# First feed-forward with seven block products for eight, its modulation columns on TensorE, and two down-panel buffers

## What was changed

The first feed-forward takes the second one's form: two halves of two blocks, phases of 5 and 6 pairs, seven products for eight, with all four down parts in that form. Its first pair is plain. Its w1, w3 and w2 are then loaded once for each half. The columns of modulation vectors 3 to 8 are made by one-column matmuls from bf16 panels, and `col_step` goes. The paired squares of its norms become single ones. In both feed-forwards the down panels get two buffers of their own, and the next phase's first two panels are asked for during the last two pairs of an up phase rather than during the down phase.

```diff
-Map = namedtuple("Map", "raw s g sil s5 w2 w2s")
-MAP2 = Map([96 * KB, 104 * KB, 178 * KB], [162 * KB, 170 * KB], 112 * KB, 154 * KB, 158 * KB, 186 * KB, 192 * KB)
+Map = namedtuple("Map", "raw s g sil s5 w")
+MAP1 = Map([138 * KB, 160 * KB, 152 * KB], [168 * KB, 182 * KB], 96 * KB, 190 * KB, 194 * KB, [176 * KB, 146 * KB])
+MAP2 = Map([96 * KB, 104 * KB, 178 * KB], [162 * KB, 170 * KB], 112 * KB, 154 * KB, 158 * KB, [186 * KB, 192 * KB])
...
-        self.wada_d = dram("w_ada", [12, 128, 2048])
-        self.wadaT_d = dram("w_adaT", [48, 128, 1024])
-        self.crep_d = dram("c_rep", [128, 1024])
-        self.w1_d = [dram("w1_ffn1", [11, 128, 2048])]
-        self.w3_d = [dram("w3_ffn1", [11, 128, 2048])]
-        self.w13_d = [None, dram("w13_ffn2", [11, 128, 4096])]
-        self.w2q_d = [None, [dram("w2q0_ffn2", [4, 128, 512 * 5]), dram("w2q1_ffn2", [4, 128, 512 * 6])]]
-        self.w2_d = [dram("w2_ffn1", [DFF, D]), dram("w2_ffn2", [DFF, D])]
+        self.wada_d = dram("w_ada", [72, 128, 1024])
+        self.w13_d = [dram("w13_ffn1", [11, 128, 4096]), dram("w13_ffn2", [11, 128, 4096])]
+        self.w2q_d = [[dram("w2q%d_ffn%d" % (ph, l + 1), [4, 128, 512 * N_PAIRS[ph]]) for ph in range(2)] for l in range(2)]
+        self.w2_d = dram("w2_ffn2", [DFF, D])
...
+    def column(self, col, off):
+        c = self.chip
+        w3 = c.bf(off, 1024).rearrange("p (k f) -> p k f", f=128)
+        for kc in range(8):
+            ins = self.mm(c.ps[:, 6, col:col + 1], w3[:, kc, :], c.scB[:, kc:kc + 1], kc == 0, kc == 7)
+        return ins
+
+    def ada_col(self, m, k, off):
+
+        if k == 0:
+            self.bank(6, ("mod", m, 0))
+        self.wait_ge(("adac", m, k), ("sc",))
+        ins = self.column(m * 8 + k, off)
+        self.then_inc(ins, "pe_ada", ("adax", m, k), *[("ada", m, k // 2)] * (k % 2))
...
-    def col_step(self, m, k, off, junk):
-        c = self.chip
-        col = m * 8 + k
-        self.wait_ge(("col", m, k), ("cF",), junk)
-        ins = self.h.scalar_tensor_tensor(out=c.f32(SPARE + 8 * KB, 1024), in0=c.f32(off, 1024), scalar=1.0, in1=c.f32(SQ, 1024), op0=ALU.mult,
-                                          op1=ALU.mult, accum_out=c.colF[:, col - 24:col - 23])
-        self.then_inc(ins, "dve_ada", ("cs", m, k))
...
+        first = [(11, 0, 0, 0, 2), (21, 1, 0, 1, 3), (12, 0, 1, 4, 5)]
...
+                u.first_mm(p0, part, j, f, blk, ba, bb)
+            for e in ((1,) if j < 2 else (2, 3, 4)):
+                u.t_sum(0, 0, t, e, j % 2, None)
+        p1 = self.up_of(0, 0, 0, 1, t)
+        for j in (1, 2):
+            u.s_sum(p1, j, ("stats", 1))
+        for part, f, blk, ba, bb in first:
+            self.first_evict(p0, part, ba, bb)
+        for j in range(4):
+            u.first_mm(p0, 22, j, 1, 1, 0, 2)
+        for j in (3, 4):
+            u.s_sum(p1, j, ("stats", 1))
+        self.first_evict(p0, 22, 0, 2)
+        for j in (3, 1, 2, 4):
+            u.g_sum(p0, j)
+        self.y_by = [("silu", p0[:3], 22), ("silu", p0[:3], 21)]
...
+        self.w_free = [(("stats", 1),), ()]
+        mods = [(m, j) for m in (2, 3, 4, 5) for j in range(4)]
+        self.later(None, self.panels(mods, [(32 + 4 * i) * KB for i in range(8)], [("h", 1, 7)] * 4 + [("h", 0, 7)] * 4))
+        u.load_w13(self.up_of(0, 0, 0, 3, t), ("first", p0[:3], 22, 1))
         for i in range(8):
+            u.load_ada(*mods[i], (32 + 4 * i) * KB, ("h", 1, 7) if i < 4 else ("h", 0, 7))
+        self.pace = [(1, 1)] * 5
+        self.up_phase(0, 0, 0, t, 1)
+        self.slow = True
+        self.down_phase(0, 0, 0, t)
+        self.pace = [(0, 0)] + [(2, 2)] * 5
+        self.later(None, self.half_squares([2, 3], (2, 3), (7, 6)))
+        last = self.up_phase(0, 0, 1, t)
+        self.drain()
+        nids = {2: 2, 3: 3}
+        self.nid = 4
+        self.later(None, self.next_half(0, nids, (2, 3), (7, 6), last, GM1, 0, lambda kc: (("gm1", kc // 2), ("mod", 0, kc // 2))))
+        self.slow = False
+        self.down_phase(0, 0, 1, t)
+        self.drain()
+        for blk in t:
+            u.spill(blk)
+        t = (2, 3)
+        self.nid = 8
+        tiles = [(m, k) for m in (6, 7, 8) for k in range(8)]
+        offs = [MAP1.g + 5 * G_TILE + 2 * i * KB for i in range(3)]
+        self.later(None, self.half_squares([4], (0,), (7,)))
+        self.later(None, self.col_tiles(tiles, offs))
+        self.later(None, self.half_squares([5], (1,), (6,)))
+        self.pace = [(2, 1)] * 5
+        self.up_phase(0, 1, 0, t)
+        self.slow = True
+        self.down_phase(0, 1, 0, t)
+        self.pace = [(2, 2)] * 6
+        self.g_by[5] = ("adax", 8, 7)
+        last = self.up_phase(0, 1, 1, t)
+        self.drain()
+        u.hb = [0, 1, 2, 3]
+        gmm = lambda kc: (("der", 4), ("mod", 3, kc // 2))
+        self.later(None, self.next_half(0, {0: 4, 1: 5}, (0, 1), (7, 6), last, GMM, 3, gmm, False))
+        self.last_squares = {2: 6, 3: 7}
+        u.sqs[6], u.sqs[7] = (HT + 16 * KB, 8), (HT + 24 * KB, 8)
+        self.slow = False
+        self.last_up = last
+        self.down_phase(0, 1, 1, t)
+        self.last_squares = {}
+        self.drain()
+        u.load_at(O_WV, 4096, u.chip.wv_d, ("wv",), ("spill", 0), ("tmp", 4, 3))
...
+    def panels(self, mods, offs, freed):
+        u = self.u
+        for n, (m, j) in enumerate(mods):
+            off = offs[n % 8]
+            u.ada_mm(m, j, off, ("adap", m, j), j == 0, ("mod", m, 0))
+            if n + 8 < len(mods):
+                u.load_ada(*mods[n + 8], off, ("ada", m, j))
+            if j == 3:
+                u.ada_add(m, 0, 4, ("ada", m, 3))
+                if m in (2, 4):
+                    u.derive(m)
+                if m in (4, 5):
+                    u.load_x(m - 2, "sp", ("ada", m, 3))
+            yield True
+
+    def col_tiles(self, tiles, offs):
+        u = self.u
+        for n in range(len(offs)):
+            u.load_col(*tiles[n], offs[n], ("prod2", (0, 0, 1, 3), 4))
+        for n, (m, k) in enumerate(tiles):
+            off = offs[n % len(offs)]
+            u.ada_col(m, k, off)
+            if n + len(offs) < len(tiles):
+                u.load_col(*tiles[n + len(offs)], off, ("adax", m, k))
+            if k == 7:
+                u.ada_add(m, 0, 4, ("ada", m, 3))
+                if m in (7, 8):
+                    u.derive(m)
+            yield True
+
+    def half_squares(self, nids, blks, banks):
+        u = self.u
+        for nid, blk, b in zip(nids, blks, banks):
+            u.sqs[nid] = (198 * KB, 2)
+            for kc in range(8):
+                u.square(nid, blk, kc, ("statg", nid, kc - 2) if kc > 1 else ("stats", nid - 1))
+                if kc:
+                    u.stats(nid, b, kc - 1, 1, 7)
+                yield True
+            u.stats(nid, b, 7, 1, 7)
...
     def quad_of(self, l, hf, ph, q, t):
-        n = N_PAIRS[ph]
-        raw = (self.mp.w2, self.raws[(n - 3) % 3], self.raws[(n - 2) % 3], self.raws[(n - 1) % 3])[q]
-        return Quad(l, hf, ph, q, n, raw, self.sums[(n - 2) % 2] if q % 2 else self.mp.w2s, self.mp, t)
+        n, w = N_PAIRS[ph], self.mp.w
+        raw = (w[0], w[1], self.raws[(n - 3) % 3], w[0])[q]
+        return Quad(l, hf, ph, q, n, raw, self.sums[(n - 2 + q) % 2], self.mp, t)
...
-                self.summing, more = self.first_quads(l, hf, ph, t), 2
-            self.up_pair(p, i, more)
-            key = p[:3]
...
-            elif self.w2_tail:
-                for e in {n - 3: range(6, 10), n - 2: range(10, 12)}.get(i, ()):
+            if self.w2_tail:
+                for e in {0: (0, 1), 1: (2, 3), 2: (4, 5), n - 3: range(6, 10), n - 2: range(10, 12)}.get(i, ()):
                     u.load_w2t(e, self.w2_tail[e], ("prod", key, 4, 1))
             else:
-                u.load_w2q(self.quad_of(l, hf, ph, i + 4 - n, t), ("prod", key, 4, 1))
+                if i == first:
+                    for q in range(2):
+                        u.load_w2q(self.quad_of(l, hf, ph, q, t), *self.w_free[q])
+                if i == n - 3:
+                    u.load_w2q(self.quad_of(l, hf, ph, 2, t), ("prod", key, 4, 1))
+                if i >= n - 2:
+                    self.load_next(l, hf, ph, t, i + 2 - n, ("prod", key, 4, 1))
+        return key
+
+    def load_next(self, l, hf, ph, t, i, after):
+
+        u, n = self.u, N_PAIRS[ph]
+        raw = self.raws[(n - 2 + i) % 3]
+        if (l, hf, ph) == (0, 1, 1):
             if i == 0:
-                if self.w2_tail:
-                    for e in range(6):
-                        u.load_w2t(e, self.w2_tail[e], *self.w2_free, *self.w2s_free)
-                else:
-                    u.load_w2q(self.quad_of(l, hf, ph, 0, t), *self.w2_free)
-        return key
-
-    def up_pair(self, p, i, more):
+                for e in range(4):
+                    u.load_at(O_WQK + e * 2 * KB, 1024, u.chip.wqk_d[e], ("wqk", e), after)
+            return
+        nt = t if ph == 0 else {(2, 3): (0, 1), (0, 1): (2, 3)}[t]
```

(222 more changed lines are left out.)

260 lines of the change are left out of this document (62 added, 198 removed).

## The computation

```python
def ada_mod(cvec, w, b):                       # 9 vectors of 1024: shift, scale, gate for 3 sub-layers
    return (silu(cvec) @ w + b).reshape(B, 9, 1024)

def swiglu(h, w1, w3, w2):                     # w1, w3: 1024 x 2816; w2: 2816 x 1024
    return (silu(h @ w1) * (h @ w3)) @ w2

def block(x, mods, ...):
    m = lambda i: mods[:, i, None, :]
    h = rmsnorm(x, norm_ffn1) * (1.0 + m(1)) + m(0)
    x = x + 0.5 * m(2) * swiglu(h, w1_ffn1, w3_ffn1, w2_ffn1)
    h = rmsnorm(x, norm_mix) * (1.0 + m(4)) + m(3)
    mix, s_f, s_b = mixer(h, ...)              # gated linear attention and a short convolution
    x = x + m(5) * mix
    h = rmsnorm(x, norm_ffn2) * (1.0 + m(7)) + m(6)
    x = x + 0.5 * m(8) * swiglu(h, w1_ffn2, w3_ffn2, w2_ffn2)
    return x, s_f, s_b
```

## The kernel as it stood

| | |
|---|---|
| median of 3 runs | 1233.11 us |
| profiled execution, its own time | 1234.65 us |
| its span, slowest core (others 1220.2 to 1231.1 us) | 1233.1 us |
| TensorE matmul busy | 1172.7 us (95%), 6068 instructions |
| VectorE busy | 749.9 us (61%) |
| ScalarE busy | 481.7 us (39%) |
| GpSimd busy | 166.9 us (14%) |
| DMA, mean | 98 GB/s of 121.45 MB |

### One profiled run, no edit

How to read it: one execution, slowest core, us unless ns; L and a number is a source line. 1 busy time by engine, 2 the same in 40 slices (tenths; PEclk the granted TensorE clock), 3 DMA queues, 4 the chain that set the end, 5 groups by cost and what they waited for, 6 DMA issues and landing times.

```text
span 1233.1 us, 18985 instructions; the slowest of 8 cores (1220.2 to 1233.1 us)
## 1 busy us (share of the span) xinstructions
PE 1172.7 (95%) x6068; PEld 541.3 (44%) x6068; DVE 749.9 (61%) x1228; ACT 481.7 (39%) x814; POOL 166.9 (14%) x276
## 2 busy tenths in 40 slices
PE   3799999999999999999999999999999999979897
PEld 0344444444444444444444444444444444434345
DVE  3233258255564256776488867677778887777535
ACT  5245100111100144677656445443245555234323
POOL 3102000100002000340445222000000000001100
PEclk9899999999999999999999999999999999989899
DMA  9995835857545311010522364052563263279403
GB/s 211 165 241 98 144 86 154 137 154 184 142 101 94 64 69 69 1 23 14 89 41 55 93 129 78 8 104 44 103 128 56 56 124 61 42 168 174 96 4 137
DMA packets 38975, 121.45 MB, mean 98 GB/s; under 512 B 4448, under 2 KB 11104, under 8 KB 33888
## 3 DMA queue, kind: packets, MB, share of 16 engines
q0 software_dynamic: 19296, 71.02, 34.8%
q1 hardware_dynamic: 19584, 49.23, 12.8%
HBM read 172.36 MB, written 14.68 MB: 152 GB/s over the span
## 4 chain that ended last, share of the span: by engine, by line
PE 85%; DMA 8%; DVE 3%; issue 2%; ACT 1%; POOL 1%; DVEq 0%; ACTq 0%; POOLq 0%
PE ps L275 84%; DMA sb_arena<-w_ffn 4%; DMA sb_arena<-w_ada 4%; DVE sb_arena L782 2%; DVE sb_arena L779 1%; ACT sb_arena L594 1%; POOL sb_arena L1091 1%; PE ps L473 0%; DVE ps L782 0%; ACT ps L594 0%; DVEq L238 0%; POOL sb_arena L1192 0%; POOL sb_arena L1153 0%; DVEq L2088 0%; ACTq L238 0%
## 5 line engine op out<-in xcount | busy, mean ns | idle before, releaser
L275 PE MATMUL ps<-sb_arena 128*128 128x512 bf16 (+3 forms) x5648 | 1128.5, 363 | 28.0 <-DVE ps L782 13.6
L275 PEld LDWEIGHTS ps<-sb_arena 128*128 128x128 bf16 (+2 forms) x5648 | 516.1, 98 | 632.5 <-issue 71.9
L594 ACT ACTIVATE sb_arena<-ps 128x512 f32<-128x512 f32 (+1 forms) x341 | 198.4, 598 | 398.5 <-PE ps L275 393.2
L782 DVE TENSOR_TENSOR sb_arena<-sb_arena,ps 128x512 bf16<-128x512 f32 (+1 forms) x192 | 130.0, 686 | 202.4 <-PE ps L275 175.8
L782 DVE TENSOR_TENSOR sb_arena<-sb_arena 128x1024 bf16<-128x1024 bf16 (+5 forms) x346 | 211.1, 632 | 63.7 <-ACT sb_arena L594 34.5
L779 DVE SCALAR_TENSOR_TENSOR sb_arena<-ps,sb_der,sb_arena 128x512 f32<-128x512 f32 (+1 forms) x192 | 139.3, 727 | 83.5 <-PE ps L275 75.0
L594 ACT ACTIVATE sb_arena<-sb_arena 128x512 bf16<-128x512 f32 (+3 forms) x194 | 122.7, 662 | 87.6 <-DVE sb_arena L779 73.5
L594 ACT ACTIVATE ps<-ps 128x512 f32<-128x512 f32 x112 | 65.2, 582 | 140.2 <-PE ps L275 133.5
L1091 POOL DMA_DIRECT2D sb_arena<-w_ffn x78 | 41.5, 547 | 577.2 <-PE ps L275 425.6
L782 DVE TENSOR_TENSOR ps<-ps,sb_arena 128x512 f32<-128x512 f32 x88 | 60.8, 698 | 37.9 <-PE ps L275 23.8
L1153 POOL TENSOR_SCALAR sb_arena<-sb_arena,sb_der,sb_modT 128x512 bf16<-128x512 f32 x40 | 41.7, 1046 | 200.1 <-DVE sb_arena L782 200.1
(11 more groups left out here) (53 smaller groups left out, 196.8 us busy)
## 6 DMA issues: line engine op xcount, KB each, us to landing
sb_arena<-w_adaT SPq DMA_DIRECT2D x48, 512.0 KB, 4.4
sb_arena<-w_ffn POOLq DMA_DIRECT2D x22, 1024.0 KB, 10.5
sb_arena<-w_ffn POOLq DMA_DIRECT2D x22, 512.0 KB, 13.0
sb_arena<-w_ffn POOLq DMA_DIRECT2D x34, 256.0 KB, 16.4
sb_arena<-w_ada POOLq DMA_DIRECT2D x12, 512.0 KB, 33.9
y<-sb_arena SPq DMA_DIRECT2D x24, 256.0 KB, 7.8
sb_arena<-w2q_ffn POOLq DMA_DIRECT2D x8, 640.0 KB, 6.3
sb_arena<-x POOLq DMA_DIRECT2D x4, 1024.0 KB, 11.2
```

The lines of the kernel that those rows point to most:

```text
L275: return self.h.matmul(out, lhsT, rhs, start=start, stop=stop, skip_group_check=onto)
L594: return self.h.activation(out=out, in_=in_, func=func, **kw)
L782: return self.h.tensor_tensor(out=out, in0=in0, in1=in1, op=op)
```

## Expected

TensorE was taken to bound the kernel where the change acts. The terms, -55 + 11 + 3.5 + 5 - 13 + 5 = -43.5 us, gave near 1190 us; the prediction was 1189 us, range 1172 to 1206 us.

## Measured

Run time went up by 3.0%.

The changed kernel took 1268.86 us, the median of 4 runs, where the kernel before took 1232.84 us. The ratio is 1.0305, with a 95% interval of 1.0279 to 1.033: 37 us slower, where 44 us faster was forecast. (In some executions the cores of one die run at a lower clock than the others; these are left out of the comparisons, and the one profile that fell into such an execution, of the run without the column transfers, is read on core 0, which was not among them.)

What follows compares the result with a forecast made beforehand.

Steps and rivals of the forecast that it cites:

- 55 us off TensorE for 256 fewer matmuls: First feed-forward: seven products for eight, less 8 for the plain first pair, save 256 matmuls at 0.2155 us, 55 us.
- 11 us for the new one-column matmuls: TensorE, modulation columns: 384 one-column matmuls are added, about 11 us, since 64 of them took 1.88 us.
- 3.5 us for more sums of squares: TensorE, first feed-forward's norms: sixteen more sums of squares, once paired, cost 3.5 us.
- 10 us for new gaps: First feed-forward: 5 us for a worse start and 5 us of new gaps at boundaries, both estimates.
- 5 us for a worse start: First 110 us: second pair needs sums of whole input and weights first, and the queue carries more; 5 us estimated.
- The rival in the prediction: First feed-forward: late panel transfers cost 3 us in each of 22 pairs, 66 us, about 1255 us; held unlikely (slower: 0.04).
- 13 us were forecast from panels asked for sooner: Second feed-forward's phase boundaries: panels asked for two pairs sooner hide most of the waits, 13 us back.

## Looking back

### Why the prediction was wrong

The main cause of the slowdown (37 us slower where 44 us faster was forecast): the panels from which the modulation columns are now made on TensorE are carried by the same queue as the feed-forward's weights, and most of them at a time when the DMA engines have nothing to spare for both. With these transfers left out, and the column matmuls kept, the changed kernel went from 1.0305 to 0.9944 of the kernel before: 44 us, more than the whole loss. (A seventh of the panels left out, those of vector 2, were loaded this way before as well.)

**What held.** The forecast took 55 us off TensorE for 256 fewer matmuls, and gave back 11 us for the new one-column matmuls and 3.5 us for more sums of squares. With the column transfers out and the squares taken ahead of their sums, the first feed-forward ended 24 us earlier than before, against a forecast of 30.5 us that allowed 10 us for new gaps. So the saving of matmuls is there, though 6 us less of it came than forecast. The one-column matmuls took 0.54 us for 16 in the dense part: 13 us for 384, not 11.

**The step that failed.** The forecast put 5 us for a worse start, and held it unlikely that transfers can't keep up, because the second feed-forward, in the same form, has a mean DMA share of 0.48, which leaves room. That is a mean over 100 us of another stage (the next 50 us there had 0.81, and a stall), and it was set against totals of 33 and 14 MB for the whole stage; the demand of a window was not worked out. From 61 to 180 us alone TensorE stood idle for 27 us. In the first phase a pair takes about 12.9 us (93.4 to 106.3 us in the trace) and needs a 1 MB panel, 81 GB/s, and with each pair go two column panels of 512 KB, 81 GB/s more. From 61 to 180 us the core's DMA engines moved 156 GB/s at a share of 0.95. The two demands together are all of that, ahead of any down panel. TensorE then waited 38.5 us for transfers after 61 us, and the gaps cost clock too: after the 11.4 us without work near 440 us it ran at 1.2 GHz from 452.6 to 456 us, and the mean was 0.90 of full speed from 61 to 180 us and 0.89 from 400 to 460 us. Before, the columns came as float32 over the other queue, issued one after another from 117 to 374 us, and VectorE, which had half its time free, took them without holding TensorE up.

**Two ways of waiting, and they differ.** When the columns were still loaded but TensorE did not wait for them, only 18 of the 44 us came back. At the start the wait moved on, from the column to the weights behind it (16.2 us for the fifth pair's panel, 9.0 us with the waits in): there the bytes are the cost. Near 440 us the 11.4 us did come back: a 256 KB column, issued right behind a pair panel and two down panels, was 21.8 us under way, and TensorE, which runs in order, stood still for a result that nothing needed yet. The trace agrees there with a rule of the Trainium skill, page "DMA: Bandwidth & Descriptors", section "Rules for kernel authors": issue a transfer early, compute, and wait for it late. (The page's reason is the fixed setup cost; here it was the time behind other transfers.) With three buffers for 24 columns it could not be issued early.

**A cost that was not in the sum.** The extra sums of squares were priced as matmuls, 3.5 us. Their place cost more: each stood right behind its own square, and TensorE waited 14.1 us for ScalarE in 15 pieces. With squares two at a time, one place ahead, and the column transfers left out as well, the kernel gained 17 us (from 0.9944 to 0.9807), and these waits were gone.

**The rival in the prediction.** It said that panel transfers can't keep up with 33 MB of weights and 14 MB of columns, and priced that at 3 us for each of 22 pairs, 66 us, near 1255 us. In kind it came true; the waits were not spread over the pairs, but stood in six places. It takes both demands: with the columns left out and the weights still read twice, no wait for a transfer was left. With the second half's weights left out instead and the columns kept, 11 us came back (interval 2 to 20): the 11.4 us near 440 us were gone, and the waits of the first half stayed. So near 440 us either demand alone could be met; the columns, most of which fall into the first half, were the larger part of the loss.

**The second feed-forward.** 13 us were forecast from panels asked for sooner, 7.7 us came. The waits for pair panels (13.6 us, under VectorE, in the kernel before) are gone, and the clock there rose from 0.97 to 0.99. But 8.5 us of waits for squares, 0.9 us before, stand in their place, since here too each sum now follows its own square where four went together before.

```profile
PE ps L275 <- DVE ps L782: 13.6, 4, 5.5
...
PE ps L271 <- ACT sb_arena L582: 8.5, 10, 2.0
```

The first row is of the kernel before, the second of the changed one. The idle time is nearly the same, 28.0 and 27.1 us. That the squares cause it there was read from the trace alone.

**What stays open.** The run without column transfers and with the squares ahead of their sums is at 0.9807 of the kernel before, where the forecast is at 0.964: 20 us above it. Of these, 9.6 us are four waits at the ends of the halves, where ScalarE loads a table and normalises the next half between its evictions. That was not tried by itself, nor was a version that computes everything with the columns spread out over the feed-forward, so how much of the 44 us could be won without leaving work out is not known.

### What to carry to other kernels

Work out the bytes that must land per microsecond in each phase, from all that shares a queue, and hold them against what it gives when it is full; a mean share from another stage says nothing of a peak. When work moves from an engine with time to spare to the one that bounds the kernel, look at what brings its operands: a transfer that only a side engine waited for becomes one that stops the main engine, in order, and everything queued behind it. Put a small sum one place further behind what it sums, not right after it.

### What the runs showed of the hardware

The two kinds of queue cost the DMA engines differently for a byte that lands. In the kernel before, the software queue used 34.8% of 16 engines for 71.02 MB (16 x 1233.1 x 0.348 / 71.02 = 97 us of one engine for each MB) and the hardware queue 12.8% for 49.23 MB, 51 us; after, it is 95 and 47 us. The software queue carries nearly all its panels from float32 to bf16, so it reads two bytes for each that lands (the page after has 206.44 MB read from HBM, for 100.90 and 23.54 MB moved by the two queues); by bytes read the two are alike. At 95 us for each MB, 16 engines would land 168 GB/s by estimate, and the four full slices behind the first show 148 to 166, with all eight cores loading.

So the change from 25.2 MB of float32 columns (48 transfers of 512 KB) to 12.6 MB more of bf16 saved the engines little (by estimate 25.2 x 51 = 1290 and 12.6 x 95 = 1200 us of one engine), though the bytes that land were halved. The Trainium skill says, on the page "DMA: Bandwidth & Descriptors", section "SWDGE vs HWDGE vs iDMA", that a transfer which changes the type can only be issued from GpSimd; no run here tried another way. In its section "Issuing engines are not separate DMA queues" it says that all issuing engines share the same 16 DMA engines. The like cost for a byte read on both queues fits that, but no run here tests it by itself.
